# Hybrid decoder layer on one core: a fourth mixed k pair per gate/up block, with two of its weight sums formed in HBM

## The chip, the cores and the metric

The kernel runs on one core of a Trainium2 chip. The metric is the device time of one execution in microseconds. The engines are TensorE (PE; PEld is its weight load), VectorE (DVE), ScalarE (ACT), GpSimd (POOL) and SyncE (SP), which issues transfers.

## The reference

One decoder layer in float32 over 256 tokens with 2048 channels. Cut to what matters here:

```
xn   = RMSNorm(h);  proj = xn @ w_in            # attention: gated delta rule and MoBA
h    = h + concat(A, B) @ w_o
hn   = RMSNorm(h)
h    = h + (silu(hn @ w_gate) * (hn @ w_up)) @ w_down      # w_gate, w_up: 2048 x 5632
h    = h + sigmoid(RMSNorm(h) @ w_ple_gate) * (p @ w_ple_proj)
```

## The kernel before

**Units.** Every weight matrix is walked in blocks of 512 columns. One unit is two k tiles (256 rows) of one block, 512 KB, and goes through a ring of four slots: SP loads `raw`, ScalarE rounds it to `w_hi` (L1163), VectorE makes `w_lo = raw - w_hi` (L1583), and TensorE takes three products of each tile, hi x hi, hi x lo and lo x hi. A plain unit is 2 k tiles x 2 token halves x 3 = 12 matmuls of 512 columns. ScalarE and VectorE run three units ahead (`LEAD`). Attention and `w_o` are units 0 to 143, gate/up A (6 blocks) 144 to 239, down A 240 to 287, gate/up B (5 blocks) 288 to 367, then down B, the per-layer projection and gate.

**Gate/up blocks.** A block holds 16 units, 8 of `w_gate` and 8 of `w_up`, in the order of `SEQ` (`FIRST_SEQ` in the very first block). Block 0 of A and of B are written out; the others run in a loop on every engine. `pair[0]` collects gate for both token halves, `pair[1]` up.

**Mixed pairs.** For the k pairs in `MIXED` the 2 x 2 x 2 small products of gate and up tiles with two token halves are made with 7 products instead of 8, in Winograd's manner (`mixed_units`, 21 matmuls for two units). They need combinations of the activations (`F_hi`, `F_lo`, made once per layer by `post("hA", b)` from the transposes of `h`) and four combinations of the weights, made each time: with g0, g1 and u0, u1 the tiles of the pair, VectorE's `split_mixed` makes `t3 = u1 - u0` (L1913), `t1 = u0 - g0` in place of u0 (L1915), `t2 = u1 - t1` (L1917) and `t4 = g1 - t2` (L1919), ScalarE rounds t3 (L1447) and t2, t4 (L1451), and VectorE makes their low parts (L1924, L1926). The slot of the gate tile can only be loaded anew when t4 is made, so SP waits for `t4_ready` there. `t_hi`, `t_lo` have one buffer: ScalarE waits for `t_used` of the pair before.

**Inside a loop block.** Behind the third unit TensorE transposes the activations of the block before (`turn_act`, 8 transposes, L930), which ScalarE copies to `actT_hi` (L1437) and VectorE to `actT_lo` (L1903). Both do it in their queues between the split of the first mixed `up` unit and the rounding of its t2 and t4 (`between`). Behind the last mixed pair ScalarE copies a bank (L1523), VectorE makes four sums (L2018 to L2023), and ScalarE two SiLUs (L1528), which free `pair[0]` for the next block's first matmul. At the end VectorE makes three sums and two products (L2027 to L2034).

**Order of a block before.** gate 0 to 3, pair 4, gate 6, pair 5, up 0, pair 7, up 1, 2, 3, 6.

Of the kernel before, what the change touches and what calls it, by code (L numbers as in the profile page):

```python
# [24 lines left out]
ALU = mybir.AluOpType  # L25
ACT = mybir.ActivationFunctionType
# [18 lines left out]
KU = 2  # L45
# [50 lines left out]
def plan():  # L96
# [61 lines left out]
    for n, (s, b) in enumerate(order):  # L158
# [17 lines left out]
MIXED = (4, 5, 7)  # L176
PLAIN = [g for g in range(UPB) if g not in MIXED]
SEQ = ([("gate", g) for g in PLAIN[:4]] + [("gate", MIXED[0]), ("up", MIXED[0])] + [("gate", g) for g in PLAIN[4:]]
       + [("gate", MIXED[1]), ("up", MIXED[1])] + [("up", PLAIN[0])]
       + [("gate", MIXED[2]), ("up", MIXED[2])] + [("up", g) for g in PLAIN[1:]])  # L180
assert len(SEQ) == 2 * UPB
FIRST_SEQ = [("gate", g) for g in PLAIN]
for n, m in enumerate(MIXED):
    FIRST_SEQ += [("gate", m), ("up", m)] + [("up", g) for g in (PLAIN[n:n + 1] if n < len(MIXED) - 1 else PLAIN[n:])]
assert len(FIRST_SEQ) == 2 * UPB
# [15 lines left out]
MIX_PG = MIX_DB + 4  # L201
SUMS = 8
# [11 lines left out]
def build(nc, A):  # L214
    FIRST, AT, BANK_OF = plan()

    with ExitStack() as ctx:
# [115 lines left out]
        warm = sb("warm", [P, 1])  # L333
        half = sb("half", [P, 2 * HEADS])
# [53 lines left out]
        t1_ready, t2_ready, t3_ready, t4_ready = (sem(f"t{n}_ready") for n in (1, 2, 3, 4))  # L388
        t3_hi_ready, t24_hi_ready, t3_lo_ready, t24_lo_ready, t_used = (
# [64 lines left out]

        block = ctx.enter_context(nc.Block())
# [3 lines left out]
        def _(sp):  # L459
# [42 lines left out]
            for u0, u1, n, at, mg, md in ((U_GUA, U_DA, FF_A, 0, MIX_GUA, MIX_DA), (U_GUB, U_DB, FF_B, FF_A, MIX_GUB, MIX_DB)):  # L502
                def gate_up(i, seq):

                    for j, (side, g) in enumerate(seq):
                        w = w_gate if side == "gate" else w_up
                        if j >= RING and seq[j - RING] in [("gate", m) for m in MIXED]:
                            sp.wait_ge(t4_ready, i * len(MIXED) + (mg + MIXED.index(seq[j - RING][1]) + 1))
                            fetch(j, w, KU * g, i * CB + at * CB)
                        else:  # L510
                            load(i * (2 * UPB) + (u0 + j), j, w, KU * g, i * CB + at * CB)

                gate_up(0, SEQ if at else FIRST_SEQ)
                with sp.Fori(1, n) as i:
                    gate_up(i, SEQ)
                seq, dm, _ = down_order(n)
                with sp.Fori(0, 2) as i:
                    for j, (side, g) in enumerate(seq):
                        k, col = at * 4 + KU * g, i * (2 * CB) + side * CB
                        if j >= RING and seq[j - RING] in [(0, m) for m in dm]:  # L520
                            sp.wait_ge(t4_ready, i * 2 + (md + dm.index(seq[j - RING][1]) + 1))
                            fetch(j, w_down, k, col)
# [22 lines left out]
        def _(pool):  # L545
# [97 lines left out]
        def _(pe):  # L643
# [279 lines left out]
            def turn_act():  # L923


                for q in range(2):
                    for kk in range(2):
                        for t in range(NT):
                            cs = slice((2 * q + kk) * P, (2 * q + kk + 1) * P)
                            m = tp(bg[q][:, kk * TOK + t * P:kk * TOK + t * P + P], act_s[t][:, cs], ident[:])  # L930
# [8 lines left out]
            def mixed_units(u, j, q, n):  # L939
# [14 lines left out]
                pe.wait_ge(t3_lo_ready, n)  # L954
                product(bg[2][:], F_hi[:, q, 2, :], F_lo[:, q, 2, :], t_hi[:, 2, :], t_lo[:, 2, :], first, last)
                pe.wait_ge(t24_lo_ready, n)
                product(bg[1][:], F_hi[:, q, 0, :], F_lo[:, q, 0, :], t_hi[:, 0, :], t_lo[:, 0, :], first, last)
                product(pair[0][1][:], xT_hi[:, k1, a1], xT_lo[:, k1, a1], t_hi[:, 1, :], t_lo[:, 1, :], False,
                        last).then_inc(t_used, 1)

            def gate_up(i, u0, b0, n0, peeled, m0):

                for j, (side, g) in enumerate(FIRST_SEQ if peeled and n0 == 0 else SEQ):
                    u = i * (2 * UPB) + (u0 + j)
                    if g in MIXED:
# [3 lines left out]
                        if q == 0:  # L969
# [33 lines left out]
                    if j == 2 and not peeled:  # L1003
# [4 lines left out]
            def down(ud, bd, n, n0, m0, turn_last):  # L1008
# [3 lines left out]
                for m in range(2):  # L1012
                    c = m + (2 if n0 else 0)
                    for j, (side, g) in enumerate(seq):
# [7 lines left out]
                        if g in dm:  # L1022
# [4 lines left out]
                            if first:  # L1027
# [6 lines left out]
                                if m and n0:  # L1034
# [13 lines left out]
                            pe.wait_ge(t3_lo_ready, count)  # L1048
                            product(bg[2][:], D_hi[:, q, 2, :], D_lo[:, q, 2, :], t_hi[:, 2, :], t_lo[:, 2, :], first, last)
                            pe.wait_ge(t24_lo_ready, count)  # L1050
                            product(bg[1][:], D_hi[:, q, 0, :], D_lo[:, q, 0, :], t_hi[:, 0, :], t_lo[:, 0, :], first, last)
                            product(pair[0][1][:], actT_hi[:, k1, a1], actT_lo[:, k1, a1], t_hi[:, 1, :], t_lo[:, 1, :], False,
                                    last).then_inc(t_used, 1)
# [31 lines left out]
            for j, (side, g) in enumerate(PG_SEQ):  # L1085
# [4 lines left out]
                if g in PG_MIXED:  # L1090
# [18 lines left out]
                    pe.wait_ge(t3_lo_ready, MIX_PG + q + 1)  # L1109
                    product(bg[2][:], E_hi[:, q, 3, :], E_lo[:, q, 3, :], t_hi[:, 2, :], t_lo[:, 2, :], first, last)  # L1110
                    pe.wait_ge(t24_lo_ready, MIX_PG + q + 1)
                    product(bg[1][:], E_hi[:, q, 1, :], E_lo[:, q, 1, :], t_hi[:, 0, :], t_lo[:, 0, :], first, last)
                    product(pair[0][1][:], xT_hi[:, k1, a1], xT_lo[:, k1, a1], t_hi[:, 1, :], t_lo[:, 1, :], False,
# [38 lines left out]
        def _(act):  # L1152
# [279 lines left out]
            def turned(n, kt):  # L1432

                for q in range(2):
                    act.wait_ge(ff_full[q], n + 1)
                    act.wait_ge(h_rstd, 2)
                    f(actT_hi[:, bass.ds(kt + 2 * q, 2), :], bg[q][:].rearrange("p (k n) -> p k n", k=2),  # L1437
                      ACT.Copy).then_inc(act_hi_ready, 1)

            def split_mixed(u, j, n, n0_first, between=None):  # L1440
# [10 lines left out]
                f(t_hi[:, 0:2, :], t24_raw[:], ACT.Copy).then_inc(t24_hi_ready, 1)  # L1451

# [657 lines left out]
```

## Time and profile before

| | |
|---|---|
| median of 3 runs | 1308.27 us (1308.11 to 1308.29) |
| span of the profiled execution, first to last instruction | 1306.8 us |
| TensorE busy | 1299.9 us, 99% |
| VectorE busy | 1041.3 us, 80% |
| ScalarE busy | 710.7 us, 54% |
| GpSimd busy | 57.2 us, 4% |
| DMA | 238.37 MB, mean 182 GB/s |

For the profiled execution the span is the only time listed; it is 1.5 us under the median of the runs. A busy matmul in a row overlaps its neighbours, so its cost is the distance between two starts. Waits list which engine waited for what, the timeline shows instructions in order of start.

### The profile page before, as it was taken

Reading aid. Unit: us, or ns where it says so; the run is one execution under the profiler, and the core shown is the slowest. Engines: PE = TensorE matmul, PEld = TensorE weight load, DVE = VectorE, ACT = ScalarE, POOL = GpSimd, SP = SyncE. Lnnn points to the kernel's source line nnn. Section 1 sums busy time; section 2 is a strip of 40 time slices with the busy share of each in tenths; the row PEclk is TensorE's granted clock in tenths of the full one; section 3 lists DMA queues with packets and bytes.
Section 4 is the critical chain, followed back from the end, with each engine's and each line's share of the span. In section 5 each row is a group of like instructions: output and inputs, shape, how many; then the busy total and the mean of one; then the engine's idle time right before and its main releaser. Section 6 shows DMA issues by size and latency. Waiting matters only on the chain.

```text
span 1306.8 us, 18407 instructions
## 1 busy us (share of the span) xinstructions
PE 1299.9 (99%) x6589; PEld 1074.1 (82%) x6589; DVE 1041.3 (80%) x1409; ACT 710.7 (54%) x946; POOL 57.2 (4%) x71
## 2 busy tenths in 40 slices
PE   9999999999999999999999999999999999999998
PEld 8788888888888888888888888888888888888887
DVE  6578885788586668999888978679888987968784
ACT  6576444544455556655555654445555555555653
POOL 5003000221000000000000000000000000000000
PEclk9999999999999999999999999999999999999999
DMA  8555554455444555665566656566666566556554
GB/s 272 178 176 162 160 147 129 146 147 148 145 127 145 178 176 161 215 219 181 188 198 205 204 187 215 182 211 188 195 205 214 181 189 210 190 178 224 178 179 163
DMA packets 126204, 238.37 MB, mean 182 GB/s; under 512 B 9711, under 2 KB 10786, under 8 KB 126138
## 3 DMA queue, kind: packets, MB, share of 16 engines
q1 hardware_dynamic: 126106, 237.48, 58.2%
q8 instruction: 42, 0.69, 0.2%
q14 instruction: 24, 0.20, 0.0%
q10 hardware_dynamic: 32, 0.01, 0.0%
HBM read 235.36 MB, written 2.10 MB: 182 GB/s over the span
## 4 chain that ended last, share of the span: by engine, by line
PE 97%; DVE 2%; ACT 0%; DMA 0%; issue 0%; DVEq 0%; ACTq 0%
PE pair L654 15%; PE pair L656 15%; PE pair L655 15%; PE pair L935 12%; PE pair L937 12%; PE pair L936 12%; PE bg L935 2%; PE bg L936 2%; PE bg L937 2%; PE bg L775 2%; PE bg L845 2%; PE bg L712 1%; PE bg L930 1%; DVE w_lo L1583 1%; PE bg L826 0%; PE bg L687 0%
## 5 line engine op out<-in xcount | busy, mean ns | idle before, releaser
L1583 DVE TENSOR_TENSOR w_lo<-raw,w_hi 128x1024 fp32r<-128x1024 f32 x442 | 533.1, 1222 | 160.7 <-ACT w_hi L1163 158.8
L1163 ACT ACTIVATE w_hi<-raw 128x1024 fp32r<-128x1024 f32 x399 | 416.4, 1056 | 254.6 <-PE pair L656 117.0
L654 PE MATMUL pair<-w_hi,xT_hi 128*128 128x512 f32 x716 | 289.7, 405 | 0.0
L656 PE MATMUL pair<-w_hi,xT_lo 128*128 128x512 f32 x716 | 279.9, 391 | 0.0
L655 PE MATMUL pair<-w_lo,xT_hi 128*128 128x512 f32 x716 | 279.4, 390 | 0.0
L656 PEld LDWEIGHTS pair<-w_hi,xT_lo 128*128 128x128 f32 x716 | 134.5, 188 | 29.1
L654 PEld LDWEIGHTS pair<-w_hi,xT_hi 128*128 128x128 f32 x716 | 134.7, 188 | 26.7 <-DVE w_lo L1583 0.3
L655 PEld LDWEIGHTS pair<-w_lo,xT_hi 128*128 128x128 f32 x716 | 134.9, 188 | 24.7
L1444 ACT ACTIVATE w_hi<-raw 128x1024 fp32r<-128x1024 f32 x43 | 45.7, 1063 | 141.5 <-DVE raw L1915 140.0
L935 PE MATMUL pair<-w_hi,actT_hi 128*128 128x512 f32 x296 | 115.7, 391 | 0.0
L937 PE MATMUL pair<-w_hi,actT_lo 128*128 128x512 f32 x296 | 115.2, 389 | 0.0
L936 PE MATMUL pair<-w_lo,actT_hi 128*128 128x512 f32 x296 | 115.2, 389 | 0.0
L935 PE MATMUL pair<-w_hi,xT_hi 128*128 128x512 f32 x226 | 88.2, 390 | 0.9 <-DVE w_lo L1583 0.9
L936 PE MATMUL pair<-w_lo,xT_hi 128*128 128x512 f32 x226 | 87.9, 389 | 0.0
L937 PE MATMUL pair<-w_hi,xT_lo 128*128 128x512 f32 x226 | 87.9, 389 | 0.0
L937 PEld LDWEIGHTS pair<-w_hi,actT_lo 128*128 128x128 f32 x296 | 55.6, 188 | 11.6
L936 PEld LDWEIGHTS pair<-w_lo,actT_hi 128*128 128x128 f32 x296 | 55.6, 188 | 11.4
L935 PEld LDWEIGHTS pair<-w_hi,actT_hi 128*128 128x128 f32 x296 | 55.6, 188 | 11.3
L1926 DVE TENSOR_TENSOR t_lo<-t_raw,t_hi 128x1024 fp32r<-128x1024 f32 x43 | 52.4, 1218 | 0.0
L935 PEld LDWEIGHTS pair<-w_hi,xT_hi 128*128 128x128 f32 x226 | 42.4, 188 | 10.5 <-DVE w_lo L1583 1.8
L937 PEld LDWEIGHTS pair<-w_hi,xT_lo 128*128 128x128 f32 x226 | 42.4, 188 | 8.9
L936 PEld LDWEIGHTS pair<-w_lo,xT_hi 128*128 128x128 f32 x226 | 42.4, 188 | 8.7
(386 smaller groups left out, 1959.8 us busy)
## 6 DMA issues: line engine op xcount, KB each, us to landing
raw<-in_w_in_dram SPq DMA_DIRECT2D x112, 512.0 KB, 3.8
raw<-in_w_gate_dram SPq DMA_DIRECT2D x88, 512.0 KB, 4.4
raw<-in_w_up_dram SPq DMA_DIRECT2D x88, 512.0 KB, 4.4
raw<-in_w_down_dram SPq DMA_DIRECT2D x88, 512.0 KB, 4.8
raw<-in_w_o_dram SPq DMA_DIRECT2D x32, 512.0 KB, 4.4
raw<-in_w_ple_gate_dram SPq DMA_DIRECT2D x32, 512.0 KB, 4.8
raw<-in_w_ple_proj_dram SPq DMA_DIRECT2D x4, 512.0 KB, 4.3
h<-in_x_dram SPq DMA_DIRECT2D x3, 512.0 KB, 7.8
```

Of the source, the lines that this page charges most:

```text
L654: mm(banks[t][:], hi[:, ts], wh, start=first, stop=False)
L655: mm(banks[t][:], hi[:, ts], wl, start=False, stop=False)
L656: m = mm(banks[t][:], lo[:, ts], wh, start=False, stop=last)
L775: m = mm(out[r][rs, j, :], lhs, rhs, start=True, stop=True)
L845: last = mm(o, l, r, start=True, stop=True)
L935: mm(o, hi, wh, start=first, stop=False)
L936: mm(o, hi, wl, start=False, stop=False)
L937: return mm(o, lo, wh, start=False, stop=last)
L1163: f(w_hi[j % RING][:], raw[j % RING][:], ACT.Copy).then_inc(hi_ready, 1)
L1444: f(w_hi[j % RING][:], raw[j % RING][:], ACT.Copy).then_inc(hi_ready, 1)
L1583: v.tensor_tensor(w_lo[j % RING][:], raw[j % RING][:], w_hi[j % RING][:].bitcast(F32), ALU.subtract).then_inc(lo_ready, 1)
L1926: v.tensor_tensor(t_lo[:, 0:2, :], t24_raw[:], t_hi[:, 0:2, :].bitcast(F32), ALU.subtract).then_inc(t24_lo_ready, 1)
```

## The change

`MIXED` grows from (4, 5, 7) to (4, 5, 6, 7). In all 11 gate/up blocks a fourth k pair is mixed. The order of a loop block becomes gate 0 to 2, pair 4, gate 3, pair 5, up 0, pair 6, up 1, pair 7, up 2, 3; that of block 0: gate 0 to 3, pair 4, up 0, pair 5, up 1, pairs 6 and 7, up 2, 3. The turn stays behind the third unit (`TURN_BEHIND`) and now goes to banks 2 and 3.

Two of the four weight sums of each gate/up pair are no longer made by VectorE. Signs are changed so that all four are plain additions: `t1 = u0 + g0` and `t3 = u0 + u1`. GpSimd makes these 44 x 2 sums in HBM (`forms`) during the units before: one form in every 8 units (`FORM_STEP`), first a copy of u0 to two places, 4 units later two adding transfers, 3 units later a wait and a signal `formed`. SP loads u1 and t1 into the slot of `up` as two transfers of 256 KB and, behind the next unit's load, t3 into `t3_raw`. In the down projection and the per-layer gate VectorE still makes all four. TensorE now takes the products of t2 and t4 first and that of t3 last; ScalarE and VectorE round in the same order.

```diff
-MIXED = (4, 5, 7)
+MIXED = (4, 5, 6, 7)
...
+    if first:
+        seq = gates + pairs[0] + ups[:1] + pairs[1] + ups[1:2] + pairs[2] + pairs[3] + ups[2:]
+    else:
+        seq = gates[:3] + pairs[0] + gates[3:] + pairs[1] + ups[:1] + pairs[2] + ups[1:2] + pairs[3] + ups[2:]
...
+TURN_BEHIND = 2
...
+FORM_STEP, FORM_START, FORM_LAG = 8, 8, 4
...
@@ sync: gate_up
+                        if formed_one:
+                            sp.dma_start(to[:, 1, :], w[:, KU * g + 1, bass.ds(col, CB)]).then_inc(raw_landed[j % RING], 16)
+                            sp.wait_ge(formed, count)
+                            sp.dma_start(to[:, 0, :], forms[bass.ds(row, P), :]).then_inc(form_landed[MIXED.index(g)], 16)
+                        else:
+                            fetch(j, w, KU * g, col)
+                        if j and seq[j - 1] in [("up", m) for m in MIXED]:
+                            q = MIXED.index(seq[j - 1][1])
+                            row = form_row(i, q, 1)
+                            if not isinstance(i, int) or mg + i + q:
+                                sp.wait_ge(t3_lo_ready, i * len(MIXED) + (mg + q))
+                            sp.dma_start(t3_raw[:], forms[bass.ds(row, P), :]).then_inc(t3_landed, 16)
...
@@ gpsimd
+            def copy_form(n):
+
+                b, q = divmod(n, len(MIXED))
+                second = w_up[:, KU * MIXED[q], b * CB:(b + 1) * CB]
+                g.dma_start(sums(n), second.unsqueeze(0).to_broadcast([2, P, CB])).then_inc(form_copied, 16)
+
+            def add_form(n):
+
+                b, q = divmod(n, len(MIXED))
+                pool.wait_ge(form_copied, 16 * (n + 1))
+                for which, w, k in ((0, w_gate, KU * MIXED[q]), (1, w_up, KU * MIXED[q] + 1)):
+                    g.dma_start(sums(n)[which], w[:, k, b * CB:(b + 1) * CB], accum_op=ALU.add).then_inc(form_added, 16)
+
+            def tell_form(n):
+
+                pool.wait_ge(form_added, 32 * (n + 1))
+                g.memset(told[:, n:n + 1], 0.0).then_inc(formed, 1)
+
+            for u in range(U_QKV, U_PP):
...
+                for lag, make in ((0, copy_form), (FORM_LAG, add_form), (2 * FORM_LAG - 1, tell_form)):
+                    n, off = divmod(u - FORM_START - lag, FORM_STEP)
+                    if not off and 0 <= n < (FF_A + FF_B) * len(MIXED):
+                        pool.wait_ge(lo_ready, u)
+                        make(n)
...
@@ tensor: mixed_units
-                pe.wait_ge(t3_lo_ready, n)
-                product(bg[2][:], F_hi[:, q, 2, :], F_lo[:, q, 2, :], t_hi[:, 2, :], t_lo[:, 2, :], first, last)
                 pe.wait_ge(t24_lo_ready, n)
                 product(bg[1][:], F_hi[:, q, 0, :], F_lo[:, q, 0, :], t_hi[:, 0, :], t_lo[:, 0, :], first, last)
-                product(pair[0][1][:], xT_hi[:, k1, a1], xT_lo[:, k1, a1], t_hi[:, 1, :], t_lo[:, 1, :], False,
+                product(pair[0][1][:], xT_hi[:, k1, a1], xT_lo[:, k1, a1], t_hi[:, 1, :], t_lo[:, 1, :], False, last)
+                pe.wait_ge(t3_lo_ready, n)
+                if turned is not None:
+                    for f in range(2):
+                        pe.wait_ge(ff_free[f], turned)
...
@@ scalar: split_mixed
-                act.wait_ge(t1_ready, n)
+                ready()
                 act.wait_ge(unit_used, u - (RING - 1))
                 f(w_hi[j % RING][:], raw[j % RING][:], ACT.Copy).then_inc(hi_ready, 1)
-                if not n0_first:
-                    act.wait_ge(t_used, n - 1)
-                f(t_hi[:, 2, :], t3_raw[:], ACT.Copy).then_inc(t3_hi_ready, 1)
                 if between:
                     between()
+                if not isinstance(n, int) or n > 1:
+                    act.wait_ge(t_used, n - 1)
                 act.wait_ge(t4_ready, n)
                 f(t_hi[:, 0:2, :], t24_raw[:], ACT.Copy).then_inc(t24_hi_ready, 1)
...
@@ vector: split_formed, split_sums
+                v.tensor_tensor(t24_raw[:, 0, :], raw[ju][:, 0, :], raw[ju][:, 1, :], ALU.add).then_inc(t2_ready, 1)
                 dve.wait_ge(t2_ready, n)
+                v.tensor_tensor(t24_raw[:, 1, :], raw[jg][:, 1, :], t24_raw[:, 0, :], ALU.add).then_inc(t4_ready, 1)
                 split(u, j)
                 if between:
                     between()
                 dve.wait_ge(t24_hi_ready, n)
                 v.tensor_tensor(t_lo[:, 0:2, :], t24_raw[:], t_hi[:, 0:2, :].bitcast(F32),
                                 ALU.subtract).then_inc(t24_lo_ready, 1)
+                dve.wait_ge(t3_hi_ready, n)
+                v.tensor_tensor(t_lo[:, 2, :], t3_raw[:], t_hi[:, 2, :].bitcast(F32), ALU.subtract).then_inc(t3_lo_ready, 1)
```

## Rows read from the trace of the kernel before

**Rows 1.** The page, part 1: busy time, share, instructions of each engine.

```profile
PE 1299.9 (99%) x6589; PEld 1074.1 (82%) x6589; DVE 1041.3 (80%) x1409; ACT 710.7 (54%) x946; POOL 57.2 (4%) x71
```

**Rows 2.** Windows between turns, two of four: length, busy us of engines, clock, DMA.

```profile
550.60:593.05 42.45, 42.45 (x193) 35.16 (x193) 39.18 (x46) 23.83 (x28) 0.00 (x0) 1.00 0.63 200
...
677.80:720.20 42.40, 42.40 (x192) 35.17 (x191) 38.85 (x46) 23.63 (x28) 0.00 (x0) 1.00 0.63 198
```

**Rows 3.** Timeline of weight loads around one turn: start us, us, what.

```profile
593.05 1.03 PEld L930 LDWEIGHTS bg<-ident,act_s 128*128 128x128 f32 x8
594.04 0.19 PEld L654 LDWEIGHTS pair<-w_hi,xT_hi 128*128 128x128 f32 x1
594.15 0.19 PEld L655 LDWEIGHTS pair<-w_lo,xT_hi 128*128 128x128 f32 x1
...
596.47 0.19 PEld L656 LDWEIGHTS pair<-w_hi,xT_lo 128*128 128x128 f32 x1
596.69 0.19 PEld L935 LDWEIGHTS bg<-w_hi,xT_hi 128*128 128x128 f32 x1
```

**Rows 4.** Waits of TensorE's weight loads, whole run: us, times, longest.

```profile
PEld pair L935 <- DVE w_lo L1583: 1.8, 2, 1.0
```

**Rows 5.** Groups of instructions on VectorE, forms apart: count, busy, mean ns.

```profile
L1926 DVE TENSOR_TENSOR t_lo<-t_raw,t_hi 128x1024 fp32r<-128x1024 f32 x43 | 52.4, 1218 | 0.0
...
L1913 DVE TENSOR_TENSOR t_raw<-raw 128x512 f32<-128x512 f32 x43 | 29.8, 692 | 4.4 <-DMA raw<-in_w_ple_gate_dram 1.2
L1924 DVE TENSOR_TENSOR t_lo<-t_raw,t_hi 128x512 fp32r<-128x512 f32 x43 | 29.4, 684 | 0.0
```

**Rows 6.** Timeline of weight loads in block 0, around its two waits.

```profile
522.90 0.19 PEld L935 LDWEIGHTS pair<-w_hi,xT_hi 128*128 128x128 f32 x1 [1.03 <-DVE w_lo L1583]
...
530.11 0.19 PEld L937 LDWEIGHTS pair<-w_hi,xT_lo 128*128 128x128 f32 x1
531.02 0.19 PEld L935 LDWEIGHTS pair<-w_hi,xT_hi 128*128 128x128 f32 x1 [0.72 <-DVE w_lo L1583]
531.13 0.19 PEld L936 LDWEIGHTS pair<-w_lo,xT_hi 128*128 128x128 f32 x1
```

**Rows 7.** Timeline of the last turn of stage A, ScalarE idle before it.

```profile
765.56 1.04 PE L930 MATMUL bg<-ident,act_s 128*128 128x128 f32 x8
...
766.19 0.60 ACT L1460 ACTIVATE xg<-bg 128x512 f32<-128x512 f32 x1 [2.04 <-PE bg L930]
```

**Rows 8.** Timeline of ScalarE behind the turn of rows 3.

```profile
594.03 1.09 ACT L1437 ACTIVATE actT_hi<-bg 128x512 f32 x2
595.00 1.06 ACT L1451 ACTIVATE t_hi<-t_raw 128x1024 fp32r<-128x1024 f32 x1
```

**Rows 9.** Timeline of VectorE behind the same turn.

```profile
594.93 1.28 DVE L1903 TENSOR_TENSOR actT_lo<-bg,actT_hi 128x512 f32 x2
596.13 0.68 DVE L1924 TENSOR_TENSOR t_lo<-t_raw,t_hi 128x512 fp32r<-128x512 f32 x1
596.73 1.22 DVE L1926 TENSOR_TENSOR t_lo<-t_raw,t_hi 128x1024 fp32r<-128x1024 f32 x1
```

**Rows 10.** Timeline, TensorE then ScalarE, from the last mixed pair to the SiLUs.

```profile
574.00 0.39 PE L937 MATMUL pair<-t_hi,xT_lo 128*128 128x512 f32 x1
...
574.43 0.60 ACT L1523 ACTIVATE act_s<-bg 128x512 f32<-128x512 f32 x1 [0.44 <-PE pair L937]
...
578.00 0.73 ACT L1528 ACTIVATE gate_s<-gate_s,h_rs 128x512 f32<-128x512 f32 x1 [0.60 <-DVE gate_s L2023]
```

**Rows 11.** Line L468 on SP: durations min/median/max in ns, then landing of its transfers.

```profile
L468 SPq DMA_DIRECT2D raw<-in_w_gate_dram x88: 367/373/577, 481.2 to 1066.2; - x88
...
DMA to landing us min/median/max: 3.5/4.4/8.4
```

**Rows 12.** Transfers of 545 to 754 us: packets, MB, share of 16 engines.

```profile
q1 hardware_dynamic: 21540, 41.51, 62.9%
```

**Rows 13.** The longest operation of GpSimd after the start, forms apart.

```profile
L606 POOL TENSOR_TENSOR T<-triu,k_fac 128x512 f32<-128x512 f32 x4 | 7.1, 1785 | 0.0
```

**Rows 14.** The chain that ended last: transposes in the second unit of gate/up.

```profile
502.97 0.45 PE bg L712 x4
```

More of the change, by code:

```diff
@@ L173, with gate_up_order @@
 LAST_PIECES = ((0, 0, CB), (1, 0, CB // 2), (1, CB // 2, CB))
-MIXED = (4, 5, 7)
+MIXED = (4, 5, 6, 7)
 PLAIN = [g for g in range(UPB) if g not in MIXED]
[L178 to L185, printed above, removed]
+def gate_up_order(first):
+    gates, ups = [("gate", g) for g in PLAIN], [("up", g) for g in PLAIN]
+    pairs = [[("gate", m), ("up", m)] for m in MIXED]
+    if first:
+        seq = gates + pairs[0] + ups[:1] + pairs[1] + ups[1:2] + pairs[2] + pairs[3] + ups[2:]
+    else:
+        seq = gates[:3] + pairs[0] + gates[3:] + pairs[1] + ups[:1] + pairs[2] + ups[1:2] + pairs[3] + ups[2:]
+    assert len(seq) == 2 * UPB
+    return seq
+FIRST_SEQ, SEQ = gate_up_order(True), gate_up_order(False)
+TURN_BEHIND = 2
 def down_order(n):
@@ L502, in _, with gate_up @@
             for u0, u1, n, at, mg, md in ((U_GUA, U_DA, FF_A, 0, MIX_GUA, MIX_DA), (U_GUB, U_DB, FF_B, FF_A, MIX_GUB, MIX_DB)):
-                def gate_up(i, seq):
+                def gate_up(i, seq, follows):
                     for j, (side, g) in enumerate(seq):
-                        w = w_gate if side == "gate" else w_up
+                        w, col = w_gate if side == "gate" else w_up, i * CB + at * CB
+                        to = raw[j % RING]
+                        formed_one = side == "up" and g in MIXED
+                        if formed_one:
+                            row, count = form_row(i, MIXED.index(g), 0), i * len(MIXED) + (at * len(MIXED) + MIXED.index(g) + 1)
@@ L507, in gate_up @@
                         if j >= RING and seq[j - RING] in [("gate", m) for m in MIXED]:
                             sp.wait_ge(t4_ready, i * len(MIXED) + (mg + MIXED.index(seq[j - RING][1]) + 1))
-                            fetch(j, w, KU * g, i * CB + at * CB)
-                        else:
-                            load(i * (2 * UPB) + (u0 + j), j, w, KU * g, i * CB + at * CB)
-                gate_up(0, SEQ if at else FIRST_SEQ)
+                        elif follows and j < RING and SEQ[j - RING] in [("gate", m) for m in MIXED]:
+                            sp.wait_ge(t4_ready, i * len(MIXED) + (mg + MIXED.index(SEQ[j - RING][1]) + 1 - len(MIXED)))
+                        else:
+                            sp.wait_ge(lo_ready, i * (2 * UPB) + (u0 + j - (RING - 1)))
@@ L514, in _, with form_row @@
+                def form_row(i, q, which):
+                    return i * (len(MIXED) * 2 * P) + ((at * len(MIXED) + q) * 2 + which) * P
+                gate_up(0, SEQ if at else FIRST_SEQ, False)
                 with sp.Fori(1, n) as i:
-                    gate_up(i, SEQ)
+                    gate_up(i, SEQ, True)
                 seq, dm, _ = down_order(n)
@@ L521, in _ @@
                             sp.wait_ge(t4_ready, i * 2 + (md + dm.index(seq[j - RING][1]) + 1))
+                            fetch(j, w_down, k, col)
+                        elif j < RING and SEQ[j - RING] in [("gate", m) for m in MIXED]:
+                            sp.wait_ge(t4_ready, i * 2 + (md + MIXED.index(SEQ[j - RING][1]) + 1 - len(MIXED)))
+                            sp.wait_ge(lo_ready, i * len(seq) + (u1 + j - (RING - 1)))
                             fetch(j, w_down, k, col)
@@ L1002, in gate_up @@
                                 burst(s)
-                    if j == 2 and not peeled:
+                    if j == TURN_BEHIND and not peeled:
                         pe.wait_ge(pair_free[1], i * 2 + b0)
```

148 lines of the change are left out of this document (89 added, 59 removed).

## The prediction

> **What bounds the kernel now.** The page comes first. TensorE is busy for 1299.9 of 1306.8 us [rows 1], so only two things move the time: fewer matmuls, or a new idle stretch in front of one. The stretches between two turns of the activations (one block of gate/up each) come next: 42.4 us, no idle TensorE, clock at its upper level (2.4 GHz), DMA busy 0.63, VectorE busy 39 of 42.4 us [rows 2]. The last figure is the warning: VectorE keeps up, with little to spare. Then the weight loads in order of time, which show what one matmul costs: from 594.15 to 596.69 eleven steps pass, 0.231 each, and over a block 42.4 us less 0.99 of transposes leave 41.4 for 183 matmuls, 0.2264 each [rows 2, 3]. The row's 0.39 us of a matmul overlaps the next and is no price. Last the waits: TensorE waits for VectorE's low parts twice, 1.8 us in all, both in the first gate/up block [rows 4].
>
> **1. Matmuls taken out.** A plain pair of k tiles costs 24 matmuls (two sides, two k, two token halves, three products), a mixed one 7 x 3 = 21. One more mixed pair in each of 11 blocks: 33 fewer, 33 x 0.2264 = **-7.5 us**. All of it lies on the path [rows 1]. Down, the per-layer gate and the attention keep their counts.
>
> **2. The first block's stalls.** Both waits of [rows 4] stand behind VectorE's queue in block 0, where each mixed pair asks for four sums (0.69 each), the split of `up`, and 0.68 + 1.22 us of low parts [rows 5]. A restarted pipe makes up a bit: the second weight load comes 0.11 after the first instead of 0.227 [rows 6], so a wait costs its gap less 0.12. From the load at 530.11 to the one at 531.02 pass 0.91, less 0.227 less 0.12 makes 0.57; the wait of 1.03, with its load of 0.19, makes 1.22 - 0.227 - 0.12 = 0.87: 1.44 us [rows 6]. Two sums per pair go (1.4 us each), more than the fourth pair's forms of `hA` 6 and the closer spacing of pairs ask. I work the block through with these durations: U5's, U6's and U7's low parts come 2.1, 0.1 and 0.7 us before they are wanted, and t24 of the last pair, now directly behind its neighbour, just on time. Value **-1.4 us**; bounds 0 (all of it stays) and -1.44.
>
> **3. The turn now stands right before a mixed pair.** Today `turn_act` comes behind plain unit 2, plain unit 3 follows, and only then the first mixed pair. In the new `SEQ` unit 3 is the mixed gate: between the end of the turn and the product that needs `t24_lo` lie 12 matmuls, not 24. Row by row, where a turn ends at 594.04: the product's load would be due at 596.69 (the load 12 matmuls on, [rows 3]). In ScalarE's queue `t24_hi` stands behind the two copies `actT_hi`, since `between()` comes first; in VectorE's `t24_lo` stands behind the two `actT_lo`. An idle ScalarE starts its copy 0.63 after the first transpose (765.56 to 766.19, [rows 7]), so 593.91, 0.12 before today's 594.03; `t24_hi` then runs 594.88 to 595.94 instead of 595.00 to 596.06 [rows 8]. VectorE ends its two `actT_lo` (594.93 to 596.13 today, [rows 9]) before that, starts `t24_lo` at 595.97 and takes 1.22: 597.19. TensorE restarts at 597.23. Gap 0.54 less 0.12: 0.42 us, in all 9 blocks that turn inside (5 and 4): **+3.8 us**. Bounds: without the 0.12 of restart and with today's later starts, 0.7 (+6.3); with an earlier ScalarE, 0.25 (+2.2). What is queued behind: `t3_lo` is wanted 1.36 later and comes 0.7 later, fine; the plain unit behind the pair comes 0.3 us before it is wanted, the thinnest margin after the turn.
>
> **4. The end of the gate.** Two plain units instead of four follow the last mixed pair. The chain from its last matmul (574.00) over the ScalarE copy (574.43) and four VectorE sums to the end of the second SiLU (578.00 + 0.73) is 4.73 us [rows 10]; the next block's first matmul may not start before it. Cover: 24 x 0.2264 = 5.44. It is hidden with 0.7 to spare (0.2 in block 0); cost **0**; a chain later by one split (1.2) would cost 0.5 in each of 10 blocks, +5.
>
> **5. VectorE and ScalarE.** Per loop block VectorE loses 6 sums for the three old pairs (4.2 us) and gains for the new one two sums, 0.68 and 1.22 (3.3 us). It stays beside TensorE, cost 0. A mixed pair with its plain neighbour asks about 6.9 us of VectorE where TensorE takes 7.5, so lateness from the turn is worked off, not passed on.
>
> **6. Transfers.** The loads of a gate/up block grow by the 256 KB of `t3` per pair, 1 MB on 8.4 MB, so the DMA share of 0.63 becomes about 0.71. SP issues 24 instead of 16 transfers, 0.37 each [rows 11], far under 42 us. `up` of the third mixed pair can only be fetched when t4 of the second is made: by my schedule 16.7 us into the block; a landing of 4.4 [rows 11] makes 21.1, and it may be 23.5 before its low part is late. Spare 2.4 us, cost 0. The 44 forms: one in 8 units. GpSimd copies 512 KB and adds 2 x 256 KB from HBM to HBM. No row shows such a transfer. Nearest: 41.51 MB in 62.9% of 209 us on 16 engines, 19.7 GB/s per busy engine [rows 12]. Spread over 16, copy and adds are 4 x 16 KB per engine, 3.3 us of engine time in 21.7 us: share 0.71 to 0.86, loads land somewhat later than 4.4. GpSimd's own rows are short (1.85 us at most, [rows 13]) and its work is small, so issuing costs nothing on the path. Cost **0**; the other bound is below, as rivals A and B. A gain is excluded but for terms 1 and 2: nothing else was on TensorE's path.
>
> **Sum.** -7.5 - 1.4 + 3.8 = -5.1: span 1306.8 to 1301.7. The profiled span stands 1.5 us under the median of the runs (1308.3), so **1303.2 us**. The forecast's own range is 1300 to 1306.
>
> **Rivals.**
> *A, the forms come too late (slower).* The last form, needed for unit 365 and so by SP at about 361, is told at unit 359: 7 us of margin, since one form takes 8 units by plan. Copy, add and tell follow each other in GpSimd's queue, and a form that takes longer than 8 x 2.72 = 21.7 us makes all later ones late. In the attention a unit is some 3.5 us (the first gate/up block begins at 499, 18 matmuls before the transposes of [rows 14], and has 144 units before it), so 28 us are there; from form 17 on, 27 forms run at 21.7. Decides from 21.7 + 7/27 = 22 us per form. Each further us costs 27 us: 23 us per form gives 1303 + 27 = 1330, 26 gives 1400. What could make it so: if the copy ran on only two engines, 256 KB each, it needs 13.3 us of engine time at 19.7 GB/s, and 27 us if it gets half of an engine that loads keep busy; with 4 us of adding that is 31, or 9 too many: +240 if it held to the end, less once TensorE waits and its loads leave the engines free. Against it: at 16 engines copy and adds are three landings, about 13 us. Between 13 and 31 I take 24 as this rival's middle: 1303 + 2 x 27 = some 1350. Chance 0.25. The Trainium skill, DMA: Bandwidth & Descriptors, section Rules for kernel authors, says that a leading zero-stride broadcast of c copies confines a transfer to at most c engines; `copy_form` leads with a broadcast of 2. By that rule this rival is the likeliest; no row of before bears on it.
> *B, loads land late beside the forms (slower).* If landing grows from 4.4 past 6.8 us while a copy runs, the third pair stalls by 0.5 to 1.5 us per block: +5 to +16, 1309 to 1319. For it: 0.71 plus adding transfers that read and write. Against: today's landings reach 8.4 us [rows 11], and outside block 0 TensorE waits for nothing. 0.12.
> *C, the stall of term 3 is 0.8 us or more per block (same).* +7 to +9 against -8.9: 1306 to 1309. For it: no slack at all in the chain. 0.13. From 1.0 us on the whole gain is gone.
> *D, no stall at the turn:* 1303.2 - 3.8 = 1299.4. 0.08.
>
> **Chances and range.** Forecast 0.42, A 0.25, B 0.12, C 0.13, D 0.08. 0.2% is 2.6 us, about what tells a change of this kernel from none: faster means under 1305.7. That is the forecast but for its upper end, and D: 0.48; same is most of C and that end: 0.15; slower is A and B: 0.37. For 8 in 10 the range must take in B, C and about half of A: 1299 to 1345.
>
> **What the profile would show.** Right: a block in the loop of 42.4 - 0.68 + 0.42 = 42.1 us; nine waits of TensorE for `t24_lo` of 0.4 to 0.6 behind transposes; none of the 1.8 us left in block 0; SP never waiting for `formed`. A: SP waiting for GpSimd in the last B blocks, GpSimd for its copy, one copy's packets on two engines. B: ScalarE waiting for landed `up` raw tiles in front of the third pair. C: the same nine waits, near 1 us. The forecast is wrong above all if the adding transfers are slow, which nothing in the trace before can tell.

## The result and the profile after

The changed kernel takes **1439.44 us** (median of 4 runs, 1437.04 to 1442.07) where the kernel before takes 1308.28: ratio 1.1001 [1.0988, 1.1015], 131 us slower. The prediction was 1303.2, with a range to 1345.

The page of the changed kernel: engines, packets, queues, landings.

```profile
PE 1338.2 (93%) x6556; PEld 1080.9 (75%) x6556; DVE 1039.5 (72%) x1390; ACT 731.0 (51%) x969; POOL 183.4 (13%) x247
...
DMA packets 191679, 296.39 MB, mean 206 GB/s; under 512 B 52655, under 2 KB 53730, under 8 KB 191610
...
q1 hardware_dynamic: 133146, 249.02, 54.1%
q0 software_dynamic: 58432, 46.46, 15.7%
...
raw<-in_w_gate_dram SPq DMA_DIRECT2D x88, 512.0 KB, 8.4
...
forms<-in_w_up_dram POOLq DMA_DIRECT2D x44, 512.0 KB, 17.6
```

Against [rows 1] the 33 matmuls are gone (6589 to 6556), yet PE is busy longer, in a span of 1440.3: it is both idle and slower. The copy of a form lands 17.6 us after its issue, and a gate load needs 8.4 where [rows 11] had 4.4. Queue q0 carries nothing but forms, and over 50,000 packets have under 512 B (9,711 before): stubs, they are called below.

Windows of the changed kernel, cut at turns: to the first turn, stage A of gate/up, down A, stage B, the rest; then one loop block.

```profile
0.00:562.30 562.30, 550.66 (x3213) 451.13 (x3214) 405.42 (x654) 305.19 (x463) 111.11 (x146) 0.99 0.70 199
562.30:824.57 262.27, 230.47 (x954) 181.65 (x952) 193.18 (x215) 128.39 (x147) 28.64 (x40) 0.95 0.76 223
824.57:1009.26 184.69, 173.01 (x742) 138.74 (x741) 131.45 (x154) 83.15 (x93) 20.06 (x28) 0.98 0.77 226
1009.26:1238.62 229.36, 186.96 (x765) 146.77 (x764) 155.56 (x172) 103.91 (x118) 21.84 (x31) 0.91 0.70 204
1238.62:1440.30 201.68, 197.10 (x888) 162.61 (x886) 153.87 (x197) 110.34 (x148) 1.77 (x2) 1.00 0.57 185
...
562.30:612.93 50.63, 44.88 (x190) 35.37 (x188) 38.02 (x43) 25.41 (x29) 5.16 (x8) 0.97 0.78 227
```

The same cuts in the kernel before:

```profile
550.65:765.33 214.68, 214.68 (x969) 178.10 (x968) 194.93 (x225) 119.99 (x137) 0.00 (x0) 1.00 0.63 200
...
932.85:1105.13 172.28, 172.28 (x778) 142.95 (x776) 155.78 (x180) 96.22 (x110) 0.00 (x0) 1.00 0.64 200
```

So the attention and block 0 lose 562.30 - 550.65 = 11.7 us, stage A 47.6, down A 184.69 - 167.52 = 17.2, stage B 57.1, and what follows nothing: 133.5, all of it while forms are made. A loop block takes 50.6 us where it took 42.4 [rows 2], of which TensorE is idle for 5.8. Down A uses no form, forms are only made beside it, and it loses too.

The waits of the changed kernel (us in all, times, longest):

```profile
POOL forms L689 <- DMA forms<-in_w_up_dram: 547.5, 35, 19.5
...
ACT w_hi L1237 <- DMA raw<-in_w_gate_dram: 91.8, 42, 5.8
ACT w_hi L1237 <- DMA raw<-in_w_down_dram: 68.1, 37, 5.6
...
PEld pair L1008 <- DVE w_lo L1677: 56.0, 37, 13.6
...
PEld pair L727 <- ACT gate_s L1621: 43.3, 9, 6.3
...
SPq L537 <- POOL told L694: 33.2, 2, 18.4
```

Where [rows 4] had 1.8 us, TensorE now waits 56 for low parts and 43 for `gate_s`. SP waits for `formed` only twice, 33 us, at the end of stage B: the forms did fall behind, but the blocks became slow as well, and that kept them nearly in step. Behind these two waits stand TensorE's two longest, 23 of the 56 us:

```profile
1192.90 0.29 PEld L1008 LDWEIGHTS pair<-w_hi,xT_hi 128*128 128x128 f32 x1 [9.49 <-DVE w_lo L1677]
1216.28 0.29 PEld L1008 LDWEIGHTS pair<-w_hi,xT_hi 128*128 128x128 f32 x1 [13.55 <-DVE w_lo L1677]
```

GpSimd's timeline shows the pace of the forms:

```profile
533.00 1.10 POOL L682 DMA_DIRECT2D forms<-in_w_up_dram  x1 [0.77 <-issue]
...
552.22 0.92 POOL L689 DMA_DIRECT2D forms<-in_w_gate_dram  x1 [16.16 <-DMA forms<-in_w_up_dram]
...
560.08 1.12 POOL L682 DMA_DIRECT2D forms<-in_w_up_dram  x1 [0.76 <-issue]
```

This form takes 27.1 us, 19.2 of it up to the end of the copy; from the first gate/up block on (507.30 to 1188.15, 26 forms) the mean is 26.2. In a block of 50.6 us eight units last 25.3. The chain that ended last, followed back from the end of the kernel, shows what this pace did. For 337 us, from the middle of down A to the end of stage B, it holds nothing but GpSimd's steps of forms, 13 forms back to back, 25.9 us each (93% of this stretch are copies and adds under way):

```profile
873.96 20.11 DMA forms<-in_w_up_dram
895.14 5.55 DMA forms<-in_w_up_dram
...
1188.15 16.35 DMA forms<-in_w_up_dram
1205.57 4.83 DMA forms<-in_w_up_dram
```

So in stage B two things go on side by side: TensorE stalls for late loads, block by block, and at this pace the last form could not be told before 1210.5 whatever TensorE did.

How a late load becomes a wait for `gate_s` is seen in ScalarE's timeline of the changed kernel, and in the weight load at its end:

```profile
596.96 1.06 ACT L1237 ACTIVATE w_hi<-raw 128x1024 fp32r<-128x1024 f32 x1 [3.85 <-DMA raw<-in_w_gate_dram]
597.93 0.58 ACT L1616 ACTIVATE act_s<-bg 128x512 f32<-128x512 f32 x1
600.89 1.06 ACT L1237 ACTIVATE w_hi<-raw 128x1024 fp32r<-128x1024 f32 x1 [2.38 <-DMA raw<-in_w_gate_dram]
601.85 1.32 ACT L1621 ACTIVATE gate_s<-gate_s,h_rs 128x512 f32<-128x512 f32 x2
```

```profile
603.22 0.19 PEld L727 LDWEIGHTS pair<-w_hi,xT_hi 128*128 128x128 f32 x1 [4.40 <-ACT gate_s L1621]
```

The bank's copy and the SiLUs need nothing from these loads. They stand behind them in the queue. Then the clock, in windows around this stall:

```profile
598.82:603.22 4.40, 0.42 (x2) 0.00 (x0) 4.18 (x6) 2.28 (x3) 0.00 (x0) 1.00 0.45 156
604.25:607.75 3.50, 3.50 (x10) 2.73 (x9) 2.59 (x4) 1.93 (x2) 1.67 (x2) 0.51 0.97 269
```

TensorE was idle for 4.4 us, and about 1 us after it restarts the granted clock is 0.51, its lower level (1.2 GHz), for 3.5 us; then it is 1.00 again. Over the run PE is busy 40.3 us longer than in the first experiment below, which has the same 6556 matmuls at a clock of 1.0; the mean granted clock here is 0.972, and 2.8% of 1440.3 us is 40.

### The profile page after: what moved, and what is told of

It is laid out like the page before. It is cut to its first block, busy times and chain, and to the rows that moved or that the text cites. A ratio compares the mean times of both kernels' runs of the same rounds, so it can differ in the third digit from the quotient of the medians.

```text
span 1440.3 us, 19042 instructions
## 1 busy us (share of the span) xinstructions
PE 1338.2 (93%) x6556; PEld 1080.9 (75%) x6556; DVE 1039.5 (72%) x1390; ACT 731.0 (51%) x969; POOL 183.4 (13%) x247
## 3 DMA queue, kind: packets, MB, share of 16 engines
q0 software_dynamic: 58432, 46.46, 15.7%
## 4 chain that ended last, share of the span: by engine, by line
PE 53%; DMA 34%; DVE 7%; issue 3%; ACT 2%; POOL 1%; SPq 0%; DVEq 0%; ACTq 0%; POOLq 0%
DMA forms<-in_w_up_dram 22%; PE pair L727 12%; PE pair L729 11%; PE pair L728 11%; DMA raw<-in_w_gate_dram 7%; PE pair L1008 4%; PE pair L1010 4%; PE pair L1009 4%; DVE w_lo L1677 3%; DMA raw<-in_w_down_dram 2%; DMA raw<-forms 2%; PE bg L848 2%; PE bg L918 1%; ACT w_hi L1237 1%; DMA t_raw<-forms 1%
## 5 line engine op out<-in xcount | busy, mean ns | idle before, releaser
L727 PE MATMUL pair<-w_hi,xT_hi 128*128 128x512 f32 x672 | 280.4, 417 | 39.9 <-DVE w_lo L1677 24.8
L729 PE MATMUL pair<-w_hi,xT_lo 128*128 128x512 f32 x672 | 269.4, 401 | 0.0
L728 PE MATMUL pair<-w_lo,xT_hi 128*128 128x512 f32 x672 | 269.3, 401 | 0.0
L727 PEld LDWEIGHTS pair<-w_hi,xT_hi 128*128 128x128 f32 x672 | 130.9, 195 | 70.7 <-ACT gate_s L1621 43.3
L729 PEld LDWEIGHTS pair<-w_hi,xT_lo 128*128 128x128 f32 x672 | 130.4, 194 | 29.2
L728 PEld LDWEIGHTS pair<-w_lo,xT_hi 128*128 128x128 f32 x672 | 131.1, 195 | 24.7
L1008 PE MATMUL pair<-w_hi,xT_hi 128*128 128x512 f32 x226 | 92.3, 409 | 37.2 <-DVE w_lo L1677 37.2
L1008 PE MATMUL pair<-w_hi,actT_hi 128*128 128x512 f32 x296 | 117.1, 396 | 7.9 <-DVE w_lo L1677 7.9
L689 POOL DMA_DIRECT2D forms<-in_w_gate_dram x44 | 37.2, 846 | 668.9 <-DMA forms<-in_w_up_dram 547.5
L1009 PE MATMUL pair<-w_lo,xT_hi 128*128 128x512 f32 x226 | 88.9, 393 | 0.0
L1010 PE MATMUL pair<-w_hi,xT_lo 128*128 128x512 f32 x226 | 88.8, 393 | 0.0
L1008 PEld LDWEIGHTS pair<-w_hi,xT_hi 128*128 128x128 f32 x226 | 42.6, 188 | 57.8 <-DVE w_lo L1677 50.0
L1524 ACT ACTIVATE t_hi<-t_raw 128x1024 fp32r<-128x1024 f32 x54 | 57.3, 1061 | 47.7 <-DVE t_raw L2005 47.7
L1008 PEld LDWEIGHTS pair<-w_hi,actT_hi 128*128 128x128 f32 x296 | 56.0, 189 | 22.2 <-DVE w_lo L1677 6.0
L2010 DVE TENSOR_TENSOR t_lo<-t_raw,t_hi 128x1024 fp32r<-128x1024 f32 x54 | 66.2, 1225 | 1.0
## 6 DMA issues: line engine op xcount, KB each, us to landing
forms<-in_w_up_dram POOLq DMA_DIRECT2D x44, 512.0 KB, 17.6
```

The costliest lines, as they stand in the source:

```text
L689: g.dma_start(sums(n)[which], w[:, k, b * CB:(b + 1) * CB], accum_op=ALU.add).then_inc(form_added, 16)
L727: mm(banks[t][:], hi[:, ts], wh, start=first, stop=False)
L728: mm(banks[t][:], hi[:, ts], wl, start=False, stop=False)
L729: m = mm(banks[t][:], lo[:, ts], wh, start=False, stop=last)
L1008: mm(o, hi, wh, start=first, stop=False)
L1009: mm(o, hi, wl, start=False, stop=False)
```

## The experiments

Each diff is against the changed kernel, cut to what matters; where a heading names an edit shown earlier (no forms, rows leading, the turn), it is in the run as well. The kernel before took 1308.66 us beside the first four; 1308.96 beside the two runs with two plain copies, the version meant to beat both, and the last run; 1308.97 beside the other three.

**The layout of the copy.**

```diff
- g.dma_start(sums(n), second.unsqueeze(0).to_broadcast([2, P, CB]))
+ g.dma_start(sums(n).rearrange("f p n -> p f n"), second.unsqueeze(1).to_broadcast([P, 2, CB]))
```

> The changed kernel, with the copy of a form laid out so that the 128 rows lead its access pattern and not the two copies; same bytes, same order. Theory 1 (a pattern led by a broadcast of 2 runs on two of the 16 DMA engines, which delays the form and every weight load that passes these two): the copy lands in 5 to 8 us instead of 17.6, no engine waits for the signal of a form, loads land in 5 to 6 us, and the time is 1303 to 1315 us. Theory 2 (the forms' bytes and the small packets of the adding transfers are too much on any engines): the copy still needs 12 us or more, and the time stays above 1380 us.

1317.93 us (1317.38 to 1323.61), ratio 1.0088 [1.0065, 1.0111]. Its page:

```profile
DMA packets 152255, 296.08 MB, mean 225 GB/s; under 512 B 13231, under 2 KB 14306, under 8 KB 152186
...
q0 software_dynamic: 19008, 46.15, 15.8%
...
forms<-in_w_up_dram POOLq DMA_DIRECT2D x44, 512.0 KB, 6.3
```

The same bytes, one transposed pattern, and 121 us of the 131 are back (3 us above the range expected). The copy lands in 6.3 us instead of 17.6. 39,424 packets of under 512 B are gone, 896 = 14 x 64 for each of the 44 copies: as if 14 of 16 engines had got only stubs. What is left, 9.3 us over the kernel before, is in TensorE's waits:

```profile
PEld pair L727 <- ACT gate_s L1621: 10.0, 8, 1.9
...
PEld pair L1008 <- ACT gate_s L1621: 2.0, 1, 2.0
```

They are short ones, at nearly every end of the gate chain (the copy of the bank, four sums and two SiLUs that free `pair[0]`).

**No forms at all.** SP loads plain `up` tiles in their place, so the two sums are left out; GpSimd makes no transfer.

```diff
- sp.wait_ge(formed, count)
- sp.dma_start(to[:, 0, :], forms[bass.ds(row, P), :])
+ sp.dma_start(to[:, 0, :], w[:, KU * g, bass.ds(col, CB)])
...
- pool.wait_ge(lo_ready, u)
- make(n)
```

> The changed kernel without any GpSimd transfer: SP loads the plain tiles of the up matrix where it loaded the two sums, same bytes and same order, so the two sums are left out of the computation. Theories 1 and 2 (only the forming in HBM costs): the terms of the prediction hold, 1303 us, within 1300 to 1306. If it is above 1310, the new order of the block, the larger loads or the turn before a mixed pair cost more than was worked out.

1306.02 us (1305.01 to 1306.77), ratio 0.9978 [0.9969, 0.9988]. TensorE's waits:

```profile
PEld bg L1006 <- DVE t_lo L2008: 6.6, 9, 0.8
PEld pair L725 <- ACT gate_s L1619: 1.1, 1, 1.1
```

The weight loads at a turn, with the transposes at 592.29:

```profile
595.71 0.19 PEld L1008 LDWEIGHTS pair<-w_hi,F_lo 128*128 128x128 f32 x1
596.61 0.19 PEld L1006 LDWEIGHTS bg<-t_hi,F_hi 128*128 128x128 f32 x1 [0.72 <-DVE t_lo L2008]
596.72 0.19 PEld L1007 LDWEIGHTS bg<-t_lo,F_hi 128*128 128x128 f32 x1
```

This is the forecast's own world, and its terms nearly fit there. The forms' transfers cost 1317.9 - 1306.0 = 12 us where they are spread over all engines, and 133 us as they were written.

**The copy alone**, in its first layout, without the two adds.

```diff
- for which, w, k in ((0, w_gate, KU * MIXED[q]), (1, w_up, KU * MIXED[q] + 1)):
-     g.dma_start(sums(n)[which], w[:, k, b * CB:(b + 1) * CB], accum_op=ALU.add)
- pool.wait_ge(form_added, 32 * (n + 1))
```

> The changed kernel without the two adding transfers per form (the sums are then only copies of one tile). Theory 1: the copy alone, still led by the broadcast, lands in 16 to 18 us, one form then takes about 20 us, less than the 21.7 of its plan, so SP no longer waits for a form at the end, but loads still land late: 1340 to 1420 us. Theory 2: the time falls to 1303 to 1320.

1396.86 us, a single run. Its copy's landings:

```profile
DMA to landing us min/median/max: 15.7/18.3/19.6
```

The copy takes as long without the adds, and SP never waits for a form. So 1396.9 - 1306.0 = 91 us come from the copy alone, through loads that land late: TensorE waits 76 us for low parts, 59 times, and 0.9 us for `gate_s`. With the adds the time is another 1439.4 - 1396.9 = 43 us longer. How these 43 split between the engine time of the adds and forms that come too late isn't shown: no run has late forms without late loads. And 91 is the price of late loads by themselves, not their share of the 131: in the changed kernel the forms' chain would have held back the end of stage B even with every load on time, unless the forms had then run faster.

**No forms, and the turn one unit earlier.**

```diff
- TURN_BEHIND = 2
+ TURN_BEHIND = 1
```

> As the run without GpSimd transfers, with the turn of the activations behind the second unit instead of the third (TURN_BEHIND = 1), so that a plain unit lies between it and the first mixed pair. By term 3 of the prediction nine stalls of 0.42 us go: 3 to 4.5 us less than the run without transfers. The rival: VectorE frees the banks too late for the earlier turn, and the time is the same or up to 5 us more.

1299.81 us (1299.28 to 1300.34), ratio 0.9937 [0.9920, 0.9953]. No wait for `t_lo` is left. The turn cost 6.2 us, more than the 3 to 4.5 expected.

**Two plain copies, led by 2, then by 8.** The rule by leading count against the idea that the broadcast itself is slow.

```diff
- g.dma_start(sums(n), second.unsqueeze(0).to_broadcast([2, P, CB]))
+ for which in range(2):
+     g.dma_start(sums(n)[which].rearrange("(p a) n -> a p n", a=2), second.rearrange("(p a) n -> a p n", a=2))
...
- pool.wait_ge(form_copied, 16 * (n + 1))
+ pool.wait_ge(form_copied, 32 * (n + 1))
```

> The forms' copy of 512 KB is made as two plain copies of 256 KB, with no broadcast at all; each pattern is laid out so that its leading dimension counts 2 (rows p, p+1 interleaved). The same bytes, the same rows, the same adds. Theory 1 (the leading count of the pattern bounds the DMA engines): both copies run on 2 engines each, maybe the same 2; a copy lands after about 9 to 18 us, and the kernel takes 1380 to 1440 us. Theory 2 (it is the zero-stride broadcast itself, two writes from one read, that makes the copy slow): both land in about 6 us as in the copy with rows leading, and the kernel takes about 1318 us.

1346.1 us, a single run. Landings of a copy of 256 KB, then the page's packets:

```profile
DMA to landing us min/median/max: 3.7/7.8/14.8
```

```profile
DMA packets 192383, 296.40 MB, mean 220 GB/s; under 512 B 53359, under 2 KB 54434, under 8 KB 192314
```

> As the run before, but the leading dimension of each copy counts 8. Theory 1: 8 engines each, landing about 6 to 8 us, 1318 to 1330 us, clearly under the layout with a leading 2. Theory 2: no difference between a leading 2 and a leading 8, both about 1318 us. Were the number of descriptors alone what costs, the two would also be alike, since both move the same rows of 2 KB.

1317.44 us, a single run (with `a=8`). The same two views:

```profile
DMA to landing us min/median/max: 3.6/5.4/7.8
```

```profile
DMA packets 158591, 296.13 MB, mean 225 GB/s; under 512 B 19567, under 2 KB 20642, under 8 KB 158522
```

Without any broadcast a leading 2 brings the stubs back (53,359) and costs 29 us against a leading 8 (19,567). A broadcast with rows leading is fast and plain copies led by 2 are slow, so the leading count is the cause, and not the broadcast. The number of stubs is not what costs 121 us: here are as many as in the changed kernel, at 93 us less. Whether stubs have a part in the 29 isn't told apart. The forecast of 1380 to 1440 for the leading 2 was too high: two copies of half the size, in flight together, each landed in 7.8 us, not 17.6. That the two ran on different engines would explain it; no record shows it.

**A version meant to beat both**: rows leading, `TURN_BEHIND = 1`, and the SiLUs ahead of the split.

```diff
 for j in range(2 * UPB):            # scalar: gate_up
+    if j == mixed_end + 1: (the two SiLUs)
     split(u, j + LEAD)
...
-    if j == mixed_end + 1: (the two SiLUs)
```

> A version meant to beat both: the copy with rows leading, the turn behind the second unit instead of the third (TURN_BEHIND = 1), and ScalarE's two SiLUs put ahead of the rounding of the next block's unit, behind whose late load they stood. From the measured pieces: 1317.9 with rows leading, less 6.2 for the turn (1306.0 to 1299.8 without forms), less the 12 us of waits for gate_s if the order in ScalarE's queue was their cause: 1300 us, range 1298 to 1304. If the waits come from the loads themselves (late landings move elsewhere in the block), only the turn's 6 us go: 1308 to 1312.

1321.82 us (1321.11 to 1323.05), ratio 1.0100 [1.0083, 1.0116]: a miss. TensorE still waits 9.8 us for `gate_s`, and the turns now wait for `act_s` (5.7 us, 5 times). The SiLUs, now earlier in the queue, wait 25 us for VectorE's sums (16 with the order as it was, in the next run), and ScalarE holds back the next rounding meanwhile.

**Only the turn moved** (rows leading, `TURN_BEHIND = 1`).

> The copy with rows leading and the turn behind the second unit, ScalarE's order as in the changed kernel. Beside the run that also moved the SiLUs (1321.8): if moving the SiLUs cost that run its gain (it held back the next units' rounding and with it act_s at the turn), this one takes 1317.9 - 6 = 1312 us. If instead the earlier turn does not fit when loads land late, it takes 1318 to 1322 us, with TensorE's waits for act_s at the turn still there.

1313.49 us (1309.86 to 1315.89), ratio 1.0040 [1.0025, 1.0056]. So moving the SiLUs alone had cost 8 us, and the earlier turn is worth about 4.4 (these runs spread over 6 us).

**The gate chain first**, rows leading. Both queues change: the chain's first part now stands ahead of the split of the unit whose load is late.

```diff
 for j in range(2 * UPB):            # scalar: gate_up, with the SiLUs as above
+    if j == mixed_end: (wait t_used, copy act_s[1] <- bg[0])
     split(u, j + LEAD)
-    if j == mixed_end: (wait t_used, copy act_s[1] <- bg[0])
...
 for j in range(2 * UPB):            # vector: gate_up
+    if j == mixed_end: (the four sums of v_s, gate_s, u_s)
     split(u, j + LEAD)
-    if j == mixed_end: (the four sums of v_s, gate_s, u_s)
```

It was run with the turn where it was and with the turn moved; the expectation of the first calls the second "the first of these three".

> As the first of these three, but with the turn left behind the third unit. Theory 3: the gate_s waits go and the nine waits for t_lo behind the turn stay at 6.6 us: 1317.9 - 10 to 12 = 1306 to 1308 us, beside 1306.0 without any forms. Rival: 1315 us or more, the waits for gate_s replaced by waits for w_lo.

1308.54 us (1306.88 to 1311.01), ratio 0.9996 [0.9987, 1.0005], with the turn where it was: 9.4 us less than with rows leading alone. TensorE's waits for `gate_s` are gone, and the nine for `t_lo` (6.6 us) are there. Then with `TURN_BEHIND = 1`:

> The copy with rows leading, the turn behind the second unit, and the end of the gate chain taken out from behind the late load: ScalarE's copy of the bank and VectorE's four sums now stand ahead of the split of the unit whose load lands late (they stood behind it), and the two SiLUs ahead of the next split. Theory 3 (the 12 us that the spread forms still cost are the gate chain queued behind one late load, in ScalarE's and in VectorE's order): TensorE's waits for gate_s (12 us with rows leading) fall under 2 us, those at the turn go as well, and the kernel takes 1299 to 1303 us, faster than the kernel before. Rival (the loads are late as such, and whatever is moved, some low part comes late instead): w_lo or act_s takes the place of gate_s, as when only the SiLUs were moved, and the kernel stays at 1308 or above.

**1303.15 us** (1302.32 to 1305.10), ratio 0.9956 [0.9942, 0.9970], 5.8 us (0.4%) under the kernel before and at the upper end of what was expected. Three ScalarE timelines show why. No forms:

```profile
576.58 1.06 ACT L1235 ACTIVATE w_hi<-raw 128x1024 fp32r<-128x1024 f32 x1 [0.82 <-DMA raw<-in_w_gate_dram]
579.11 0.60 ACT L1614 ACTIVATE act_s<-bg 128x512 f32<-128x512 f32 x1 [1.47 <-PE bg L1008]
```

Rows leading:

```profile
580.34 1.06 ACT L1237 ACTIVATE w_hi<-raw 128x1024 fp32r<-128x1024 f32 x1 [2.57 <-DMA raw<-in_w_gate_dram]
581.30 0.58 ACT L1616 ACTIVATE act_s<-bg 128x512 f32<-128x512 f32 x1
```

Chain first, turn moved:

```profile
580.16 0.60 ACT L1609 ACTIVATE act_s<-bg 128x512 f32<-128x512 f32 x1 [1.66 <-PE bg L1010]
581.21 1.06 ACT L1237 ACTIVATE w_hi<-raw 128x1024 fp32r<-128x1024 f32 x1 [0.45 <-DMA raw<-in_w_gate_dram]
```

The releaser of the copy tells it: TensorE's bank in the first, nothing in the second (it was ready and stood behind the rounding), the bank again in the third. With rows leading VectorE's `w_lo` of that unit stood ahead of the sums in the same way (581.43, the first sum 582.57). What is left of waits in the best version, and one of its blocks:

```profile
PEld pair L1008 <- DVE w_lo L1677: 3.1, 5, 1.0
```

```profile
633.46:675.18 41.72, 41.72 (x190) 34.61 (x189) 38.08 (x44) 25.44 (x29) 5.02 (x8) 1.00 0.90 276
```

**No forms, but all four sums on VectorE**, with the turn earlier and the SiLUs ahead as in the version that took 1321.82 us. GpSimd makes no transfer. SP loads both halves of `up`.

```diff
- split_formed(u, j + LEAD, ...)
+ split_summed(u, j + LEAD, ...)
```

> The fourth mixed pair without any form in HBM: VectorE makes all four sums of all four gate/up pairs, as before it did for three; turn behind the second unit and SiLUs ahead of the rounding. Tells whether the adding transfers were needed at all. VectorE's work per block grows from 39.2 by 4 sums of 0.69 and 0.68 + 1.22 to about 43.8 us of block time of some 41.7: if VectorE is then the bound, a block takes 43.8 or more and the kernel 1308 - 1.5 + 10 x 1.4 = about 1322 us, range 1312 to 1335, with TensorE waiting for w_lo and t_lo. If VectorE had slack that its busy time hides (its records overlap), it is 1300 to 1305.

1345.75 us (1345.42 to 1346.01), ratio 1.0283 [1.0266, 1.0300]. The largest of TensorE's waits:

```profile
PEld pair L1001 <- DVE w_lo L1670: 34.6, 39, 2.6
```

VectorE is the bound, worse than the 1322 expected. The order of the SiLUs, which cost 8 us elsewhere, is in it too; how much it costs here wasn't measured. Even less 8 us it would stand 29 above the kernel before, so the sums did have to leave VectorE for a fourth pair to pay.

## Why the prediction was wrong, step by step

**Term 1, -7.5: right.** A loop block without waits takes 41.72 us in the best version, 42.4 - 0.68.

**Term 2, -1.4: right for the waits named, not for the block.** Without forms both are gone, but block 0 waits 1.1 us for `gate_s`, where the cover had been worked out at 0.2.

**Term 3, +3.8: right mechanism, mis-sized.** All nine waits are there. The gap is 596.61 - 595.71 - 0.23 = 0.67 where 0.54 was worked out; less 0.12 of restart, 0.55 for 0.42, 5.0 us over nine turns. The 0.12 between is the earlier start of ScalarE, which did not happen: 593.27 is 0.98 after the transposes, as it was before the change (593.05 to 594.03). [rows 7] was the wrong row to take it from. Moving the turn gave 6.2 us, of which some 0.6 is the wait of block 0, halved.

**Term 4, cost 0: right only while loads land in 4.4 us.** Without forms no loop block waits. With them ScalarE and VectorE meet a late load ahead of the chain: 12 us with rows leading, 48 in the changed kernel (43.3 and another 4.9 under L1008). The working looked at the chain's own durations and its cover of 5.44 us, and not at what stands in front of it in two queues: a rounding and a low part of the next block, which wait for a load.

**Term 5, cost 0: right.** VectorE is busy 38.1 us a block.

**Term 6, cost 0: this is the step that failed.** The forecast spread the copy over 16 engines, put copy and adds at 13 us a form and the delay of the loads at nothing. The copy landed in 17.6 us, a form took 26.2, gate loads landed in 8.4 instead of 4.4, and the transfers cost 133 us. The experiments with leading counts show that the pattern decides it. By the rule of the Trainium skill that the prediction cited (DMA: Bandwidth & Descriptors, Rules for kernel authors) the copy gets at most two engines; the landings and the 14 x 64 stubs agree, though no record names an engine. "Three landings, about 13 us" was right for the other layout: 6.3 for the copy, 5.5 and 6.7 for the two adds, side by side. (GpSimd's longest operation [rows 13] takes 1.99 us and not 1.85; nothing rests on it.)

**Rival A: right in its cause and near in its price, with a second price left out.** It counted forms that come too late, 27 us for each us over 22; at the 26.2 measured that makes 1303 + 27 x 4.2 = 1416 (the recorded "26 gives 1400" is 1411 by the same rate). Its signs are there: SP waits at the end of stage B, and the chain that ended last holds only forms for 337 us. What it gave no price are the loads: late loads by themselves cost 91 us with the copy alone, and in the changed kernel they are seen in the attention and the down projection too. That is B's contention with A's cause. B expected it at the third pair; it was met at the gate chain and at the low parts. B's argument against itself, that today's landings reach 8.4 us, misread [rows 11]: that line loads every weight, the 8.4 is one of `w_in`, and before the change no gate load took over 5.5. How much of the 131 us is A's late forms and how much late loads stays open, as said at the run with the copy alone.

**The weights of the cases.** Taking 24 us per form as A's middle, between 13 and a worked-out 31, put the range's end at 1345, and nothing in the rows had spoken for the lower values. The prediction itself said that by the rule A was the likeliest, and gave it 0.25: the case whose mechanism was known in numbers was weighed too low.

**The clock** was in no case. The long stalls went with TensorE's lower clock level, and of the 1440.3 - 1315.6 = 124.7 us between the spans of the two layouts 40.3 are longer matmuls and 84.4 idle time.

**Sum of what ran.** 1308.3 - 7.5 - 1.4 + 1.1 + 5.0 = 1305.5 without forms (measured 1306.0). The last two steps are measured differences: 12 for spread forms, to 1317.9, and 121 for the layout, to 1439.4.

## What to carry to other kernels

Write a transfer's pattern so that a long dimension leads, rows before copies: it moves the same bytes, and here the other order cost 121 us. When loads get slower, read the in-order queues for what stands behind a wait for a load without needing it, on every engine of the chain at once: moving one link alone cost 8 us, moving the whole chain ahead gave 9 to 10. A transfer that hides nothing of its own can still be dear, since its price is paid by everybody's loads.

## What the runs showed of the hardware

- A copy of 512 KB from HBM to HBM in GpSimd's queue lands in 6.3 us spread and 17.6 narrow, and its issue takes 0.75 against 1.10 us.
- Adding transfers use more engine time for a byte than the copy: with adds q0 takes 15.8% of 16 engines over 1315.6 us, the narrow copy alone 5.8% over 1395.1. For 22.8 and 23.4 MB that is 127 and 81 us of all 16 engines, 1.6 times as much (if spread and narrow copies use the same engine time). With the narrow copy on both sides (15.7% over 1440.3 us, less the 81) it is 145 us for 23.1 MB, 1.8 times.
- Forms spread evenly, with the loads of them, raise the DMA share of a block from 0.63 to 0.87 to 0.90 and the landing of a gate load from 4.4 to 5.1 or 5.8 us, and TensorE can still run without a wait.
- After an idle stretch of 4.4 us (to 603.22) TensorE's granted clock stood at 0.51 for 3.5 us, beginning about 1 us after it had restarted. It isn't the same each time: behind the stall of 6.3 us that ends at 552.21 it had fallen before the restart; behind two short ones it was 0.50 from about the restart in one case (2.3 us, 686.08) and stayed at 1.00 in the other (2.2 us, 923.48).
